# One-core two-layer trunk: order of the router's logits, the signal for the convolution's input, the last weight pieces and the output stores

## The chip, the cores and the metric

The kernel runs on one core of one Trainium2 chip, as a single launch. The metric is the device time of one execution in microseconds; of several executions the median is taken. TensorE (PE) multiplies matrices, VectorE (DVE) and ScalarE (ACT) work on rows and read PE's results from PSUM, GpSimd (POOL) helps in one stage, and SyncE (SP) issues most transfers.

## The reference

Input `x` is 256 tokens of 1024 float32. Two layers each add a mixer and then a mixture of experts:

```
x = x + diff_attention(rms_norm(x)) ; x = x + hier_moe(rms_norm(x))      # layer 0
x = x + conformer_conv(rms_norm(x)) ; x = x + hier_moe(rms_norm(x))      # layer 1
```

`hier_moe` computes 4 group logits and 32 expert logits per token, picks the best group, then the best two of its eight experts, and adds `weight * (silu(t @ w_gate[e]) * (t @ w_up[e])) @ w_down[e]` for these two. The weights of one expert are three matrices of 2 MB (1024x512, 1024x512, 512x1024), so both layers together read 192 such matrices, 402 MB. `conformer_conv` is a product 1024 to 2048, a gate, a depthwise convolution of 31 taps, a layer norm and a product 1024 to 1024.

## The kernel before, in words

Tokens are split in two tiles of 128 (`NT = 2`). All weights go through one ring of nine SBUF buffers of 2 MB (`RING`). SP issues the pieces in one fixed order; `load` waits on `piece_used` until the piece nine places earlier has been used. So nothing but this order and the use of the pieces decides when a transfer may start. PE counts up `piece_used` at the last matmul of each piece (or ACT and DVE wait for that count, through `up_at` and `down_at`, which turn an expert into a place in the order).

Four phases follow each other: attention, experts of layer 0, convolution, experts of layer 1. Between two phases stands a norm. For the router phases it is in `join` on DVE: for each tile the mixer's result is added to `x`, ACT takes the sum of squares and the root (`norm` on ACT, L816 and L819), DVE scales the rows into `h` (`normalise`, L1079 and L1080), PE transposes them in two halves (`turn_rows`, L369), and DVE (`turned_in`, L1088) and for the last half ACT (L825) bring them into `hT` with the gain.

`experts(l)` on PE then does this: transposes of tile 0; when called back by `turn_rows`, `start_from_zero` for PSUM banks 0 and 1 (a product with zeros that opens the accumulation, L604); transposes of tile 1; the logits of tile 0 and then of tile 1 (L619: 8 matmuls each, 36 columns wide, each with a new 128x128 weight load); `start_from_zero` for banks 2 and 3; six `keep_awake` matmuls (L376), whose result nobody reads. DVE's `route` waits for both tiles' logits and picks the experts (L1299 to L1332). PE waits for `picked` and counts (L628 on), gathers the rows of the chosen tokens by matmul (L652) and starts on the experts. A float32 matmul stands in the trace as two MATMUL rows, so 8 matmuls are 16 rows.

Per expert PE does gate, up (L665) and down (L696) products of 64 rows; ACT takes the silu (L1010), DVE multiplies (L1430), PE transposes the hidden rows (`turn_hidden`, L675), ACT copies them out (`hidden_out`, L1014), and after the down product ACT copies the result out (`down_out`, L1021). Every second expert the pair is added to the four PSUM banks of the output (`combine`, L707). The order of pieces is gate e+1, down e, up e+1; at the end it is gate 31, down 30, up 31, down 31, and PE and ACT have the same order. After the last `combine`, DVE adds the four banks to `x` (L1490), two adds of 512 columns per tile, each tile when its two banks are complete. One memset (L1509) then signals `x_ready` by 4 at once. A part for experts with more than 64 tokens stands between, under `If(late > SLOTS)`; the trace has none of its instructions.

Before the convolution, ACT's squares of tile t wait for `x_ready`, and they are written over `h[:, t]`. As the convolution's parameters lie in `h[:, 1]` until PE has transposed them (L504 to L508), ACT's squares of tile 1 also wait for `params_turned`. PE runs `keep_awake(8)` ahead of these transposes. GpSimd loads the output bias once `x_ready` is 4 (L1538).

At the very end SP waits for `x_ready[4]` and issues two stores of 512 KB (L349).

Of the kernel before, what the change touches and what calls it, by code (L numbers as in the profile page):

```python
# [91 lines left out]
def build(nc, x_in, consts_in, p, out):  # L92
# [7 lines left out]
    with ctx:  # L100
# [158 lines left out]
        def up_at(l, e):  # L259
            return 3 * e + (MOE_BASE[l] + 1)  # L260

        def down_at(l, e):
            return 3 * e + (MOE_BASE[l] + 3) if not (isinstance(e, int) and e == EXPERTS - 1) else MOE_BASE[l] + 95
# [6 lines left out]
        def _(sp):  # L270
# [21 lines left out]
            def load_moe(l):  # L292
# [11 lines left out]
                load(at + 1, down_src(l, EXPERTS - 2))  # L304
                load(at + 2, up_src(p["moe_w_up"], l, EXPERTS - 1))
# [41 lines left out]
            sp.wait_ge(x_ready[4], 4)  # L347
            for t in range(NT):
                sp.dma_start(out[0, t * P:(t + 1) * P, :], x[:, t, :]).then_inc(out_stored, 16)  # L349
            sp.wait_ge(out_stored, 16 * NT)  # L350
# [7 lines left out]
        def _(pe):  # L358
# [13 lines left out]
            def keep_awake(n):  # L372


                for _ in range(n):
                    pe.matmul(psum[:, 7, 0:T], ones, con[:, 0:T], start=True, stop=True)  # L376
# [123 lines left out]
            def convolution():  # L500
                keep_awake(8)
# [8 lines left out]
                mm.then_inc(C["params_turned"], 1)  # L510
                turn_rows(2)
                all_turned(2, 1)
# [85 lines left out]
            def experts(l):  # L598
# [8 lines left out]
                def start_first_tile():  # L607

                    pe.wait_ge(m["zero"], 1)
                    start_from_zero((0, 1))  # L610

                turn_rows(2 * l + 1, start_first_tile)
                if l == 0:
                    pe.wait_ge(params_loaded, PARAM_DMAS * 16)

                for t in range(NT):
                    all_turned(2 * l + 1, t)
                    for c in range(KC):
                        mm = pe.matmul(psum[:, 5, 64 * t:64 * t + CHOICES], hT[:, c, t * P:(t + 1) * P],  # L619
                                       router_w[:, l, c, :], start=(c == 0), stop=(c == KC - 1))  # L620
                    mm.then_inc(m["logits"], 1)
                start_from_zero((2, 3))
# [78 lines left out]
                def combine(pair, last=False):  # L701
# [3 lines left out]
                    for t in range(NT):  # L705
# [4 lines left out]
                        if last or t == NT - 1:  # L710
                            mm.then_inc(m["combined"], 1)
# [47 lines left out]
                down(e - 1, False, at + 1, 0)  # L759
                up(at + 2, 0, rows_in, bank, 256)  # L760
# [8 lines left out]
                with pe.If(late > SLOTS):  # L769
                    with pe.Fori(0, EXPERTS) as e:  # L770
                        pe.wait_ge(m["ov_added"], 4 * e + 1)
                        for f in range(FC):
# [12 lines left out]
                            mm.then_inc(m["ov_freed"], 1)  # L785

# [8 lines left out]
        def _(act):  # L795
# [7 lines left out]
            def norm(ph):  # L803
# [4 lines left out]
                for t in range(NT):  # L808
                    if ph > 0:
                        act.wait_ge(x_ready[ph], 2 * (t + 1))  # L810
                        if ph == 2 and t == 1:
                            act.wait_ge(C["params_turned"], 1)
# [3 lines left out]
                    nc.scalar.activation(h[:, t].rearrange("q c k -> q (c k)"), x[:, t, :], ACT.Square,  # L816
# [180 lines left out]
            def experts(l):  # L997
# [44 lines left out]
                hidden_out(EXPERTS - 2)  # L1042
                down_out(EXPERTS - 2, 0)
                silu(EXPERTS - 1, both_bank(EXPERTS - 1))
# [5 lines left out]
                with act.If(late > SLOTS):  # L1050
                    with act.Fori(0, EXPERTS) as e:
                        for f in range(FC):
                            act.wait_ge(m["ov_gu"], FC * e + f + 1)
                            nc.scalar.activation(ovf["silu"], psum[:, 4, 0:T], ACT.Silu).then_inc(m["ov_silu"], 1)

# [3 lines left out]
            experts(1)  # L1059


        @block.vector
        def _(dve):
# [29 lines left out]
            def norm(ph):  # L1093
                for t in range(NT):
                    normalise(ph, t)
# [310 lines left out]
            def experts(l):  # L1406
# [102 lines left out]
                V.memset(st["gp"], 0.0).then_inc(x_ready[2 * l + 2], 4)  # L1509
# [112 lines left out]
```

## Time and profile before

| | us |
|---|---|
| median of 3 runs (1239.48 to 1245.2) | 1243.82 |
| the profiled execution's own time | 1245.31 |
| its span in the profile | 1243.6 |
| PE busy | 1171.5 (94%) |
| DVE busy | 302.6 (24%) |
| ACT busy | 260.9 (21%) |
| POOL busy | 47.5 (4%) |
| ring transfers L276: 435.15 MB on its queue | 84.5% of 16 engines' span |
| mean TensorE clock granted (1 is 2.4 GHz) | 0.986 |

Matmuls are pipelined and the profile models their ends, so PE's 94% is not a limit by itself. Rows of the timeline and of the chain begin with a start and a duration in microseconds. The clock column is 1.00 at 2.4 GHz and 0.50 at 1.2 GHz.

### The profile page before, as it was taken

What the parts mean: (1) busy time and instruction counts of PE and PEld (TensorE: products, weight loads), DVE (VectorE), ACT (ScalarE), POOL (GpSimd) and SP (SyncE); (2) the same over time, 40 slices, a digit from 0 to 9 for tenths busy, and PEclk for the clock granted to TensorE, in tenths of its full rate; (3) what the DMA queues carried; (4) which work ended last, traced back from release to release, by engine and by line L of the source; (5) the groups of instructions that cost most, each with busy time, mean ns of one, the idle gap of its engine ahead of it and who ended that gap; (6) DMA issues with size and microseconds to landing.
All of it is one profiled execution on the core that took longest, in us unless ns stands there. A gap on an engine that the chain in (4) does not pass through costs nothing.

```text
span 1243.6 us, 19289 instructions
## 1 busy us (share of the span) xinstructions
PE 1171.5 (94%) x8018; PEld 666.0 (54%) x8018; DVE 302.6 (24%) x780; ACT 260.9 (21%) x609; POOL 47.5 (4%) x51
## 2 busy tenths in 40 slices
PE   6998999999999999999979999999999999998997
PEld 3444567555555544444448855755555555444443
DVE  3365343111111111111127943411111111111111
ACT  2256420111111111111123651011111111111111
POOL 0000000020000000000003800000000000000000
PEclk9999989999999999999999998999999999999999
DMA  9893116999999999999999233499999999999995
GB/s 333 270 351 127 67 69 236 419 405 428 426 427 430 429 426 429 428 429 430 428 394 371 107 136 136 143 418 427 428 427 427 429 427 428 429 428 429 429 427 212
DMA packets 54306, 436.57 MB, mean 351 GB/s; under 512 B 16240, under 2 KB 16592, under 8 KB 29680
## 3 DMA queue, kind: packets, MB, share of 16 engines
q1 hardware_dynamic: 53584, 435.15, 84.5%
q8 instruction: 37, 0.61, 0.2%
q0 software_dynamic: 672, 0.71, 0.2%
q14 instruction: 13, 0.11, 0.0%
HBM read 434.79 MB, written 1.05 MB: 350 GB/s over the span
## 4 chain that ended last, share of the span: by engine, by line
PE 73%; DMA 23%; ACT 2%; DVE 1%; issue 1%; SPq 0%; ACTq 0%; DVEq 0%
PE psum L665 27%; DMA ring<-in_moe_w_up 19%; PE psum L696 12%; PE psum L707 7%; PE psum L466 6%; PE psum L545 5%; DMA ring<-in_moe_w_down 3%; PE psum L652 2%; PE psum L486 2%; PE psum L590 2%; PE psum L675 2%; PE psum L619 1%; PE psum L376 1%; DMA ring<-in_diff_w_in 1%; PE psum L393 1%
## 5 line engine op out<-in xcount | busy, mean ns | idle before, releaser
L665 PE MATMUL psum<-ring,scratch 128*64 128x256 f32 x4096 | 477.0, 381 | 23.9 <-DMA ring<-in_moe_w_gate 14.4
L665 PEld LDWEIGHTS psum<-ring,scratch 128*64 128x64 f32 x4096 | 285.1, 137 | 196.4 <-issue 54.0
L696 PE MATMUL psum<-ring,scratch 128*64 128x512 f32 x1024 | 231.3, 593 | 9.5 <-DMA ring<-in_moe_w_down 9.0
L1430 DVE TENSOR_TENSOR scratch<-scratch,psum 128x256 f32<-128x256 f32 x64 | 38.4, 600 | 535.0 <-ACT scratch L1010 535.0
L696 PEld LDWEIGHTS psum<-ring,scratch 128*64 128x64 f32 x1024 | 73.1, 137 | 131.2 <-issue 123.4
L1021 ACT ACTIVATE scratch<-psum 64x512 f32<-64x512 f32 x128 | 75.6, 591 | 316.6 <-PE psum L696 315.0
L707 PE MATMUL psum<-scratch,router_w 128*128 128x512 f32 x256 | 118.4, 605 | 2.8 <-ACT scratch L1021 2.8
L466 PE MATMUL psum<-ring,hT 128*128 128x512 f32 x192 | 86.7, 603 | 0.8 <-DMA ring<-in_diff_w_in 0.8
L1014 ACT ACTIVATE scratch<-psum 128x256 f32<-128x256 f32 x64 | 24.5, 383 | 267.1 <-PE psum L675 267.1
L707 PEld LDWEIGHTS psum<-scratch,router_w 128*128 128x128 f32 x256 | 46.0, 189 | 61.9 <-issue 61.9
L1010 ACT ACTIVATE scratch<-psum 128x256 f32<-128x256 f32 x64 | 24.5, 383 | 185.3 <-PE psum L665 185.3
L1436 DVE COPY router_w<-psum 128x256 f32<-128x256 f32 x32 | 13.5, 423 | 189.4 <-PE psum L683 189.4
L545 PE MATMUL psum<-hT,ring 128*128 128x256 f32 x256 | 58.2, 391 | 1.3 <-DVE hT L1088 1.3
L466 PEld LDWEIGHTS psum<-ring,hT 128*128 128x128 f32 x192 | 36.1, 194 | 41.6 <-issue 40.3
L545 PEld LDWEIGHTS psum<-hT,ring 128*128 128x128 f32 x256 | 50.3, 197 | 9.4 <-DVE hT L1088 1.7
L675 PEld LDWEIGHTS psum<-con,scratch 128*64 128x64 f32 x1024 | 41.2, 138 | 10.3 <-DVE scratch L1430 1.9
L1255 DVE SCALAR_TENSOR_TENSOR psum<-scratch,psum 128x256 f32<-128x256 f32 x112 | 44.6, 482 | 0.1
L675 PE MATMUL psum<-con,scratch 128*64 128x64 f32 x1024 | 41.0, 222 | 1.5 <-DVE scratch L1430 1.5
L1548 POOL TENSOR_TENSOR h<-h 128x512 f32<-128x512 f32 (+1 forms) x30 | 37.1, 1235 | 34.4 <-ACT h L950 30.4
L652 PE MATMUL psum<-scratch,h 128*128 128x128 f32 x256 | 31.9, 279 | 1.6 <-DVE scratch L1441 1.6
L652 PEld LDWEIGHTS psum<-scratch,h 128*128 128x128 f32 x256 | 30.0, 192 | 6.1 <-issue 4.0
L486 PE MATMUL psum<-ring,scratch 128*128 128x512 f32 x64 | 30.9, 628 | 1.0 <-ACT scratch L869 0.8
(186 smaller groups left out, 651.1 us busy)
## 6 DMA issues: line engine op xcount, KB each, us to landing
ring<-in_moe_w_gate SPq DMA_DIRECT2D x64, 2048.0 KB, 26.9
ring<-in_moe_w_up SPq DMA_DIRECT2D x64, 2048.0 KB, 28.9
ring<-in_moe_w_down SPq DMA_DIRECT2D x64, 2048.0 KB, 29.4
ring<-in_diff_w_in SPq DMA_DIRECT2D x6, 2048.0 KB, 19.6
ring<-in_conv_w_in SPq DMA_DIRECT2D x4, 2048.0 KB, 31.9
ring<-in_diff_w_out SPq DMA_DIRECT2D x2, 2048.0 KB, 16.4
ring<-in_conv_w_out SPq DMA_DIRECT2D x2, 2048.0 KB, 21.0
x<-in_x SPq DMA_DIRECT2D x2, 512.0 KB, 4.5
```

What stands on the lines that cost most here:

```text
L466: mm = pe.matmul(psum[:, n % 2, :], hT[:, c, (n % 2) * P:(n % 2 + 1) * P], w[:, c, :], start=(c == 0), stop=(c == KC - 1))
L486: mm = pe.matmul(psum[:, 2 * t + n, :], att["qk"][:, t, (4 * half + c) * P:(4 * half + c + 1) * P], w[:, c, n * 512:(n + 1) * 512], start= ...
L545: mm = pe.matmul(psum[:, j, gate * T:(gate + 1) * T], w[:, c, j % 4 * P:(j % 4 + 1) * P], hT[:, c, :], start=(c == 0), stop=(c == KC - 1))
L652: mm = pe.matmul(psum[:, bank, (c - c0) * P:(c - c0 + 1) * P], h[:, t, c, :], moe["sel"][:, FILLS[n][0], t, :], start=(t == 0), stop=(t == ...
L665: mm = pe.matmul(psum[hf * SLOTS:(hf + 1) * SLOTS, bank, col:col + 256], rows_in[:, c, :], w[:, c, hf * 256:(hf + 1) * 256], start=(c == 0 ...
L675: mm = pe.matmul(psum[at, 6, f * SLOTS:(f + 1) * SLOTS], moe["hid"][:, f, :], ident[:, at], start=True, stop=True)
L696: mm = pe.matmul(psum[hf * SLOTS:(hf + 1) * SLOTS, 5, :], moe["hidT"][:, f, :], w[:, f, hf * 512:(hf + 1) * 512], start=(f == 0), stop=(f ...
L707: mm = pe.matmul(psum[:, 2 * hf + t, :], moe["combT"][l][:, t * P:(t + 1) * P], moe["outs"][:, hf * 512:(hf + 1) * 512], start=False, stop ...
L1021: nc.scalar.activation(moe["outs"][odd * SLOTS:(odd + 1) * SLOTS, hf * 512:(hf + 1) * 512], psum[hf * SLOTS:(hf + 1) * SLOTS, 5, :], ACT.C ...
L1255: ins = V.scalar_tensor_tensor(out=dst, in0=src, scalar=weight, in1=acc, op0=ALU.mult, op1=ALU.add)
L1430: V.tensor_tensor(moe["hid"].rearrange("q c k -> q k c"), moe["silu"].rearrange("q (k c) -> q k c", c=FC), psum[:, bank, 256:512].rearrang ...
L1548: nc.gpsimd.tensor_tensor(conv["acc"][:, both, :], conv["acc"][:, both, :], conv["prod"][:, n % 3, both, :], ALU.add).then_inc(C["pool_ste ...
```

## The change

Five things are edited.

- In `experts(l)` on PE the logits of tile 0 move to between the transposes of tile 0 and of tile 1. Of the zero products for banks 2 and 3, one stands before the logits of tile 1 and one after.
- The last adds to `x` wait for their bank alone (`combined` now counts each bank of the last pair) and signal `x_ready` by 1 each. The memset that signalled 4 is gone. Every engine's overflow part ends with its own wait inside the `If`.
- At the convolution's start the squares go to a free part of `hT`, so ACT doesn't wait for `params_turned`; DVE's scaling of tile 1 does. `keep_awake(8)` becomes 4 ahead of the parameters' transposes, 3 before the rows' and 2 after.
- The last four weight pieces are gate 31, up 31, down 30, down 31, in the order of loading, on PE and on ACT (`silu(31)` before `down_out(30)`).
- The output is stored by ACT's queue in four transfers of 256 KB, each as soon as its 512 columns are ready.

```diff
         def up_at(l, e):
-            return 3 * e + (MOE_BASE[l] + 1)
+            return 3 * e + (MOE_BASE[l] + 1) if not (isinstance(e, int) and e == EXPERTS - 1) else MOE_BASE[l] + 93
         def down_at(l, e):
-            return ... if not (isinstance(e, int) and e == EXPERTS - 1) else MOE_BASE[l] + 95
+            return ... if not (isinstance(e, int) and e >= EXPERTS - 2) else MOE_BASE[l] + 64 + e
...
                 load(at, up_src(p["moe_w_gate"], l, EXPERTS - 1))
-                load(at + 1, down_src(l, EXPERTS - 2))
-                load(at + 2, up_src(p["moe_w_up"], l, EXPERTS - 1))
+                load(at + 1, up_src(p["moe_w_up"], l, EXPERTS - 1))
+                load(at + 2, down_src(l, EXPERTS - 2))
                 load(at + 3, down_src(l, EXPERTS - 1))
...
-            sp.wait_ge(x_ready[4], 4)
-            for t in range(NT):
-                sp.dma_start(out[0, t * P:(t + 1) * P, :], x[:, t, :]).then_inc(out_stored, 16)
-            sp.wait_ge(out_stored, 16 * NT)
...
             def convolution():
-                keep_awake(8)
+                keep_awake(4)
...
                 mm.then_inc(C["params_turned"], 1)
+                keep_awake(3)
                 turn_rows(2)
+                keep_awake(2, 3)
                 all_turned(2, 1)
...
-                turn_rows(2 * l + 1, start_first_tile)
-                if l == 0:
-                    pe.wait_ge(params_loaded, PARAM_DMAS * 16)
-                for t in range(NT):
+                def logits(t):
                     all_turned(2 * l + 1, t)
+                    if l == 0 and t == 0:
+                        pe.wait_ge(params_loaded, PARAM_DMAS * 16)
                     for c in range(KC):
                         mm = pe.matmul(psum[:, 5, 64 * t:64 * t + CHOICES], ...)
                     mm.then_inc(m["logits"], 1)
-                start_from_zero((2, 3))
+                def first_tile():
+                    pe.wait_ge(m["zero"], 1)
+                    start_from_zero((0, 1))
+                    logits(0)
+                turn_rows(2 * l + 1, first_tile)
+                start_from_zero((2,))
+                logits(1)
+                start_from_zero((3,))
                 keep_awake(6)
...
-                        if last or t == NT - 1:
-                            mm.then_inc(m["combined"], 1)
+                            if last:
+                                mm.then_inc(m["combined"], 1)
+                    if not last:
+                        mm.then_inc(m["combined"], 1)
...
                 up(at, 0, rows_in, bank, 0, {KC // 2: lambda: turn_hidden(e - 1)})
-                down(e - 1, False, at + 1, 0)
-                up(at + 2, 0, rows_in, bank, 256)
+                up(at + 1, 0, rows_in, bank, 256)
+                down(e - 1, False, at + 2, 0)
                 turn_combine(EXPERTS // 2 - 1, both_bank(e - 1))
                 turn_hidden(e)
                 down(e, True, at + 3, 0)
...
# ScalarE
-                        if ph == 2 and t == 1:
-                            act.wait_ge(C["params_turned"], 1)
-                    nc.scalar.activation(h[:, t]..., x[:, t, :], ACT.Square,
+                    unread = hT[:, 0:4]... if ph == 2 else h[:, t]...
+                    nc.scalar.activation(unread, x[:, t, :], ACT.Square,
...
                 hidden_out(EXPERTS - 2)
+                silu(EXPERTS - 1, both_bank(EXPERTS - 1))
                 down_out(EXPERTS - 2, 0)
-                silu(EXPERTS - 1, both_bank(EXPERTS - 1))
...
+            for t in range(NT):
+                for hf in range(2):
+                    act.wait_ge(x_ready[4], 2 * t + hf + 1)
+                    cols = slice(hf * 512, (hf + 1) * 512)
+                    act.dma_start(out[0, t * P:(t + 1) * P, cols], x[:, t, cols]).then_inc(out_stored, 16)
+            act.wait_ge(out_stored, 16 * NT * 2)
...
# VectorE
             def norm(ph):
                 for t in range(NT):
+                    if ph == 2 and t == 1:
+                        dve.wait_ge(C["params_turned"], 1)
                     normalise(ph, t)
...
                 for t in range(NT):
-                    dve.wait_ge(m["combined"], EXPERTS // 2 + t)
                     for hf in range(2):
+                        dve.wait_ge(m["combined"], EXPERTS // 2 + 2 * t + hf)
                         cols = slice(hf * 512, (hf + 1) * 512)
-                        ins = V.tensor_tensor(x[:, t, cols], x[:, t, cols], psum[:, 2 * hf + t, :], ALU.add)
-                link(ins)
+                        V.tensor_tensor(x[:, t, cols], x[:, t, cols], psum[:, 2 * hf + t, :], ALU.add).then_inc(
+                            x_ready[2 * l + 2], 1)
                 with dve.If(late > SLOTS):
+                    dve.wait_ge(x_ready[2 * l + 2], 4)
...
-                V.memset(st["gp"], 0.0).then_inc(x_ready[2 * l + 2], 4)
```

## Rows read from the trace of the kernel before

**Rows 1.** Windows: busy time of each engine, then granted clock, DMA share, GB/s.

```profile
180.00:200.00 20.00, 20.00 (x153) 15.80 (x152) 11.11 (x47) 2.54 (x6) 0.00 (x0) 0.99 0.25 90
...
1200.00:1220.00 20.00, 18.46 (x147) 9.90 (x145) 2.21 (x5) 2.33 (x5) 0.00 (x0) 1.00 1.01 430
```

**Rows 2.** Chain of waits: start, duration in us, what; router of layer 1, then experts.

```profile
767.38 6.44 PE psum L619 x32
...
777.39 2.83 PE psum L376 x12
780.23 0.56 PE psum L628 x4
...
1167.88 40.29 DMA ring<-in_moe_w_up
```

**Rows 3.** Timeline of the router of layer 1: start, duration, engine, line, count.

```profile
762.55 1.88 PE L604 MATMUL psum<-scratch 128*128 128x512 f32 x4
...
763.08 1.28 DVE L1088 TENSOR_TENSOR hT<-psum,norm_gain 128x512 f32<-128x512 f32 x2
...
766.29 1.09 PE L369 MATMUL psum<-con,h 128*128 128x128 f32 x8 [1.86 <-DVE h L1080]
...
767.48 1.14 ACT L825 ACTIVATE hT<-psum,norm_gain 128x128 f32<-128x128 f32 x4 [2.81 <-PE psum L369]
...
773.86 0.23 DVE L1299 TENSOR_TENSOR scratch<-psum,router_b 128x72 f32<-128x72 f32 x1 [5.57 <-PE psum L619]
...
778.35 0.23 DVE L1332 TENSOR_TENSOR scratch<-scratch 128x64 f32<-128x64 f32 x1
```

**Rows 4.** Window of the logits' line L619 alone: PE, PEld, clock, DMA share.

```profile
767.20:767.50 0.30, 0.28 (x4) 0.30 (x4) 1.00 0.89 382
```

**Rows 5.** Windows with the granted clock: convolution's first matmuls, router, last combine.

```profile
653.30:658.80 5.50, 5.50 (x14) 4.47 (x15) 4.12 (x3) 1.37 (x2) 0.00 (x0) 0.55 1.03 407
659.00:665.00 6.00, 6.00 (x30) 5.28 (x29) 1.53 (x4) 0.47 (x1) 0.00 (x0) 1.00 1.05 427
767.80:777.30 9.50, 9.50 (x34) 7.43 (x34) 3.51 (x17) 2.52 (x7) 0.00 (x0) 0.50 0.09 39
1232.55:1233.88 1.33, 0.00 (x0) 0.00 (x0) 0.00 (x0) 1.18 (x2) 0.00 (x0) 1.00 0.00 0
```

**Rows 6.** Timeline from the last adds of layer 0 to the convolution.

```profile
642.00 1.28 DVE L1490 TENSOR_TENSOR x<-x,psum 128x512 f32<-128x512 f32 x2 [0.43 <-PE psum L707]
...
643.66 1.06 ACT L816 ACTIVATE h<-x 128x1024 f32<-128x1024 f32 x1 [3.98 <-DVE stat L1509]
...
643.93 0.58 POOL L1538 DMA_DIRECT2D scratch<-in_conv_b_out  x1 [387.94 <-DVE stat L1509]
...
645.27 1.46 PE L376 MATMUL psum<-con 128*128 128x256 f32 x6 [1.15 <-issue]
...
647.58 1.06 ACT L816 ACTIVATE h<-x 128x1024 f32<-128x1024 f32 x1 [2.44 <-PE psum L508]
...
650.67 1.25 PE L369 MATMUL psum<-con,h 128*128 128x128 f32 x8 [2.17 <-DVE h L1080]
...
653.26 15.02 PE L545 MATMUL psum<-hT,ring 128*128 128x256 f32 x57 [1.34 <-DVE hT L1088]
```

**Rows 7.** Timeline of the kernel's end.

```profile
1223.07 1.21 ACT L1021 ACTIVATE scratch<-psum 64x512 f32<-64x512 f32 x2 [4.78 <-PE psum L696]
...
1228.87 3.65 PE L696 MATMUL psum<-ring,scratch 128*64 128x512 f32 x16 [0.53 <-issue]
...
1237.62 1.28 DVE L1490 TENSOR_TENSOR x<-x,psum 128x512 f32<-128x512 f32 x2 [0.43 <-PE psum L707]
...
1239.29 0.82 SPq L349 DMA_DIRECT2D out<-x  x2
```

**Rows 8.** The stores' line L349: from issue to landing.

```profile
DMA to landing us min/median/max: 2.6/3.1/3.6
```

**Rows 9.** DMA issues: the output bias, size and time to landing.

```profile
scratch<-in_conv_b_out POOLq DMA_DIRECT2D x1, 512.0 KB, 8.2
```

More of the change, by code:

```diff
@@ L259, in up_at @@
         def up_at(l, e):
-            return 3 * e + (MOE_BASE[l] + 1)
+            return 3 * e + (MOE_BASE[l] + 1) if not (isinstance(e, int) and e == EXPERTS - 1) else MOE_BASE[l] + 93
         def down_at(l, e):
-            return 3 * e + (MOE_BASE[l] + 3) if not (isinstance(e, int) and e == EXPERTS - 1) else MOE_BASE[l] + 95
+            return 3 * e + (MOE_BASE[l] + 3) if not (isinstance(e, int) and e >= EXPERTS - 2) else MOE_BASE[l] + 64 + e
         def both_bank(e):
@@ L370, in turn_rows, with keep_awake @@
                     mm.then_inc(rows_turned[ph], 1)
-            def keep_awake(n):
+            def keep_awake(n, bank=7):
                 for _ in range(n):
-                    pe.matmul(psum[:, 7, 0:T], ones, con[:, 0:T], start=True, stop=True)
+                    pe.matmul(psum[:, bank, 0:T], ones, con[:, 0:T], start=True, stop=True)
             def all_turned(ph, t):
@@ L605, in start_from_zero @@
                                   skip_group_check=True)
-                def start_first_tile():
-                    pe.wait_ge(m["zero"], 1)
-                    start_from_zero((0, 1))
-                turn_rows(2 * l + 1, start_first_tile)
-                if l == 0:
-                    pe.wait_ge(params_loaded, PARAM_DMAS * 16)
-                for t in range(NT):
+                def logits(t):
                     all_turned(2 * l + 1, t)
+                    if l == 0 and t == 0:
+                        pe.wait_ge(params_loaded, PARAM_DMAS * 16)
                     for c in range(KC):
@@ L785, in experts @@
                             mm.then_inc(m["ov_freed"], 1)
+                    pe.wait_ge(m["ov_added"], 4 * EXPERTS + 1)
             pe.wait_ge(identity_loaded, 16)
@@ L810, in norm @@
                         act.wait_ge(x_ready[ph], 2 * (t + 1))
-                        if ph == 2 and t == 1:
-                            act.wait_ge(C["params_turned"], 1)
                     else:
                         act.wait_ge(x_loaded[t], 16)
-                    nc.scalar.activation(h[:, t].rearrange("q c k -> q (c k)"), x[:, t, :], ACT.Square,
+                    unread = hT[:, 0:4].rearrange("q c k -> q (c k)") if ph == 2 else h[:, t].rearrange("q c k -> q (c k)")
+                    nc.scalar.activation(unread, x[:, t, :], ACT.Square,
                                          accum_out=st["ss"][:, t:t + 1]).then_inc(squares, 1)
@@ L1054, in experts @@
                             nc.scalar.activation(ovf["silu"], psum[:, 4, 0:T], ACT.Silu).then_inc(m["ov_silu"], 1)
+                    act.wait_ge(m["ov_added"], 4 * EXPERTS + 1)
             attention()
@@ L1533, in overflow @@
                                 "o q f -> q (o f)")).then_inc(m["ov_loaded"], 16)
+                    pool.wait_ge(m["ov_added"], 4 * EXPERTS + 1)
             def convolution():
```

## The prediction

> **What bounds the kernel now.** I read the windows first, for the share of the transfer engines. Late in a layer's experts it is 1.01 at 430 GB/s; just before a layer's experts it is 0.25 [rows 1]. So the weights run as one unbroken stream through most of each layer, and the stream can't begin until PE uses its first pieces, because the ring of nine is full by then. The chain of waits says the same: in the experts of layer 1 it passes over transfers, one of them 40.29 us long [rows 2]. The reader is to see two things in this. Within the experts PE's speed doesn't matter. But whatever brings PE's first expert product forward frees the first buffer earlier, and moves the whole stream and the layer's end by the same amount. The stages that count one for one are therefore the router, the convolution with its norm, and the last microseconds. I read these as timelines.
>
> **Router, both layers.** Before: tile 1's transposes start at 766.29, PE having stood still for 1.86 us [rows 3]. All 32 rows of logits follow, 6.44 us on the chain, and PE is still in `keep_awake` until the count begins at 780.23 [rows 2]. Most of this is at 1.2 GHz: the clock column reads 0.50 from 767.80 to 777.30 [rows 5].
> After: the zero products end at 762.55 + 1.88 = 764.43, and tile 0's `hT` is ready at 763.08 + 1.28 = 764.36 [rows 3], so tile 0's logits start at about 764.45. At 2.4 GHz four logits rows took 0.30 us, so 0.075 each, with their weight loads filling the window; I take 0.10 [rows 4]; 16 rows make 1.65 with the last one's end. They end at 766.1, before the wait that ends at 766.29, so tile 1's transposes are not delayed. ACT's copy begins 1.19 later and takes 1.14 [rows 3], to 768.62; one zero product (0.94, half of 1.88) lies beside it. Tile 1's logits run from 768.75 to 770.4. DVE began `route` at 773.86 and ended the picks at 778.35 + 0.23, 4.72 later [rows 3]; now it begins at 770.45 and ends at 775.2. PE meanwhile does the other zero product and 12 `keep_awake` rows of 0.22 (2.83 for 12 on the chain, part of it at half speed) [rows 2], to 774.0, and waits for 1.3 us. The count starts at 775.3 instead of 780.23 [rows 2]: 4.9 us per layer. What is late next is DVE's picking.
> This holds if the clock stays up. The clock fell after PE had stood still for 1.86 us in the router [rows 3, 5] and 2.17 us before the convolution [rows 6]; it stayed at 1.00 through 1.33 us of standing still at the last combine [rows 5]. The new wait of 1.3 us is nearest to that row. But behind it come three microseconds of small counting products, and one layer's dip may come. A dip costs half of its length if PE sets the pace: half of 5.5 us is 2.8 [rows 5]. Lower bound per layer: logits of tile 1 at half speed (3.3 instead of 1.65), the zero product and `keep_awake` at half speed (1.88 + 5.2) give 779.1 and a gain of 1.1. Upper bound 4.9. I take the full 4.9 twice less one dip: 9.8 - 2.8 = 7.0 for both layers. In layer 0 the same sequence stands in the trace around 169 us, and the wait on the router's parameters that moves with tile 0's logits was over long before.
> The Trainium skill (TensorE: Matmul & The Clock Gate, Part 1) says that the number of slow matmuls of one kernel changes from run to run. By that rule the dip may appear in one execution and not in the next; it is the reason to weigh the all-clear case as a rival below, and the rows here, from one execution, can't show it.
>
> **The convolution's start.** Before: the last adds end at 642.00 + 1.28 = 643.28 and ACT begins the squares at 643.66. PE's last six `keep_awake` rows start at 645.27 after a gap of 1.15 which nothing in the profile explains, and the parameters' transposes come behind them; only then does ACT start on tile 1 (647.58). Tile 1's transposes start at 650.67 and the first convolution product at 653.26, 2.59 later [rows 6].
> After: the last add ends 0.64 earlier, at 642.64, as it is one of two that no longer wait for each other. ACT's squares of tile 0 begin with the first tile's adds at 641.0 and those of tile 1 at 642.7; both roots are done by 644.4. PE does 8 rows of `keep_awake` (to 643.8), has the 1.15 gap or not, and transposes the parameters by 645.7 (0.76 for them). (The parameters' share is what lies between 645.27 + 1.46 and 647.58.) DVE scales tile 1 after that: of the 3.09 from ACT's start on tile 1 to its transposes the squares and the root take 1.5, the scaling 1.55 [rows 6], so to 647.25. PE: 6 rows of `keep_awake` to 647.0, tile 0's transposes (some 0.85 before the next can follow) to 647.85, then tile 1's at once. With ACT's copy as in the router they need 2.4 to the first product, as the last half is the longest step: 650.3. That is 3.0 us earlier. If the gap goes away it is 4.1; if `keep_awake` and transposes stack up by half a microsecond more it is 2.5.
> Then the clock. In 653.30 to 658.80 PE did 14 rows at a clock of 0.55, in the next 6 us 30 rows at 1.00 [rows 5]. 14 rows at the faster pace take 2.8 us, so 2.7 are lost. Now PE works from the last combine to the product with pauses near 1 us only, and those rows should run at 2.4 GHz: 2.8 with the last 0.1 before 653.30. Bounds 0 and 2.8; I take 2.8, as the wait of 2.17 us is what goes. Sum 5.8 us. PE works without a break in the product that follows (57 rows in 15.02 us) [rows 6], so this isn't lost to another engine there. GpSimd's bias transfer goes out at about 643.0 in place of 643.93 and needs 8.2 us [rows 6, 9]: it lands at 651.2, just behind the product's start. DVE's bias adds wait for it, and the cover is the product's first results; if that cover failed it would cost 1 us.
>
> **The last pieces.** Transfers arrive at the same times, only up 31 and down 30 change places. Before, down 31 started at 1228.87 [rows 7], after silu, multiply, transposes and copy of expert 31. Now down 30 is the product ahead of it, and ACT's two copies (1.21) [rows 7] and the hidden copy (0.4) lie between: 1226.5 + 0.05 + 1.21 + 0.45 = 1228.2, a gain of 0.6 in layer 1. In layer 0 the piece itself lands near that time, so 0. Bounds -0.2 (ACT's copies now exposed) and 0.9; I take 0.6 for both.
>
> **The end.** The last add ends at 1237.62 + 0.64 = 1238.26 instead of 1238.90, and the memset goes: ACT issues the last store at 1238.35 and not 1239.29 (SP's first) or some 0.4 later (its second) [rows 7]. The two stores of 512 KB landed after 2.6 and 3.6 [rows 8]; the second shared the engines with the first. The last 256 KB has three stores ahead of it that began 0.6 or more earlier. I take 2.6, landing at 1240.95 against 1239.7 + 3.6 = 1243.3: 2.3 us. Bounds: 3.6 to landing gives 1.3, 2.0 gives 2.9. Nothing is queued behind these issues on ACT.
> The Trainium skill (DMA: Bandwidth & Descriptors, Bandwidth) advises transfers of 1 MiB or more and speaks against four of 256 KB. If each paid its start by itself, one after the other, the last of four at 2.6 would land at 1236 + 10.4 = 1246.4, 3 us later than now, and the sum would be 5.4 us worse; the two stores in the trace, however, overlapped.
>
> **Not costing anything.** Squares written to `hT` are the same instruction. The waits inside `If(late > SLOTS)` are never reached. The counts of `combined` are on matmuls that run anyway.
>
> **The sum.** 7.0 + 5.8 + 0.6 + 2.3 = 15.7 us. The profiled execution took 1245.3 (span 1243.6), so 1229.6; the median before is 1.5 lower, so 1228. Sum of the lower bounds: 2.2 + 2.5 + 0 - 0.2 + 1.3 = 5.8, or 1238; of the upper ones: 9.8 + 4.1 + 2.8 + 0.9 + 2.9 = 20.5, or 1223.
>
> **Rivals.**
> - *The half clock stays.* Logits are narrow, and PE at 100% busy in 767.80 to 777.30 didn't bring the clock back [rows 5]. If a dip comes in both routers and at the convolution: 2 x (4.9 - 2.8) + 3.0 + 0.6 + 2.3 = 10.1, about 1234. Against it: the long waits that preceded each dip are filled. 0.20.
> - *No dip at all*, all else as forecast: 18.5, 1225. 0.15.
> - *The stream is bound from an earlier point*, so the routers and the convolution only wait for their pieces: what is left is the end, 2.9, 1241. For it: the share of 1.01. Against it: the 0.25 before the experts [rows 1]. 0.06.
> - *Slower.* The new wait of 1.3 us behind `keep_awake` and the small counting products put PE at 1.2 GHz just as it gathers and starts the first experts, and it stays there. Until the stream is unbroken PE sets the pace, and half of that time is lost. It decides from 16 us of added half-speed loss over both layers, that is 16 us of half clock in each layer. With 20 us in each: 20 - 15.7 = 4 slower, 1248, and with more than 23 in each over 0.5% slower. Against it: the longest low stretch seen is 9.5 us [rows 5], and it ended under steady products. 0.02.
> The forecast itself has 0.57.
>
> **Numbers.** 0.5% is 6.2 us and is about what a measurement of this kernel can tell from none. Faster: all but the third rival and the last, and a bit off for the bounds' lower end: 0.91. Same 0.07, slower 0.02. Range 1222 to 1236: the third rival and the tails stay out.
>
> **What would show it.** Router: L619 in two groups of 16 rows, one ahead of tile 1's transposes; the count 9 us after them (13.9 before), with a wait of PE on DVE's pick ahead of it; clock 1.00 throughout. Convolution: first L545 row 8.4 us after the last add of `x` begins, against 11.3, and the first 30 rows in some 7 us. Experts: the stream's length unchanged, its start earlier. End: last store issued 0.1 after the last add, 2.6 to landing. The forecast fails if the clock is 0.50 in the count or the gathers, or if the time from the count to the last down product grows by what the router gained.

## The result, and the profile after

The changed kernel took 1228.3 us (median of 6 runs, 1227.67 to 1232.19), the kernel before, in the same session, 1244.39 us (6 runs, 1239.48 to 1246.97). The ratio is 0.9892, with an interval of 0.9868 to 0.9916. Run again later beside other kernels it took 1228.46 us against 1242.71, ratio 0.989 (0.9857 to 0.9924). The forecast was 1228 us.

The profiled execution took 1228.04 us, its span is 1225.8 us and its mean clock 0.996; before these were 1245.31, 1243.6 and 0.986. The two profiles laid side by side, as starts in us worked out from the timelines, with "changed, 2nd" the later profile of the same kernel:

| start of | before | changed | gained so far | changed, 2nd |
|---|---|---|---|---|
| tile 1's transposes, layer 0 | 168.72 | 164.62 | 4.1 | 166.94 |
| first expert product, layer 0 | 190.47 | 185.02 | 5.5 | 187.34 |
| down 31, layer 0 | 633.25 | 626.94 | 6.3 | 630.15 |
| first convolution product | 653.26 | 646.16 | 7.1 | 647.43 |
| first sigmoid of the convolution | 662.93 | 653.34 | 9.6 | 654.61 |
| tile 1's transposes, layer 1 | 766.29 | 756.73 | 9.6 | 758.01 |
| first expert product, layer 1 | 788.04 | 773.84 | 14.2 | 778.30 |
| down 31, layer 1 | 1228.87 | 1213.86 | 15.0 | 1219.76 |
| end of the span | 1243.6 | 1225.8 | 17.8 | 1231.7 |

The first line is not the change: nothing is edited ahead of it but the order of the logits, of which only tile 0's stand before it. The before profile has a stretch of half clock in attention from 119.0 us, and the first profile of the changed kernel has none there. These two rows are windows of that stretch, of before and then of after (columns as in [rows 1]):

```profile
119.00:125.80 6.80, 6.54 (x22) 3.73 (x22) 2.14 (x7) 4.14 (x12) 0.00 (x0) 0.50 0.15 65
```

```profile
119.00:125.80 6.80, 6.03 (x28) 3.47 (x30) 3.01 (x11) 4.46 (x18) 0.00 (x0) 1.00 0.00 0
```

At most half of the 6.8 us is explained by that. The second profile of the changed kernel has no half clock there either and reaches the line 2.3 us later than the first. `e2_conv` below, with the old router order, reaches it at 164.25, sooner than either. So I put 13.7 of the 17.8 us between the two profiles down to the change, and 4.1 to how these two executions happened to differ.

**Router.** Timeline of layer 1 after; it answers to [rows 3]:

```profile
752.97 1.88 PE L602 MATMUL psum<-scratch 128*128 128x512 f32 x4
...
754.83 1.98 PE L610 MATMUL psum<-router_w,hT 128*128 128x36 f32 x16
...
756.73 1.09 PE L365 MATMUL psum<-con,h 128*128 128x128 f32 x8
...
757.66 1.02 PE L602 MATMUL psum<-scratch 128*128 128x512 f32 x2
757.92 1.14 ACT L828 ACTIVATE hT<-psum,norm_gain 128x128 f32<-128x128 f32 x4 [2.83 <-PE psum L365]
...
759.21 1.95 PE L610 MATMUL psum<-router_w,hT 128*128 128x36 f32 x16 [0.52 <-ACT hT L828]
...
761.19 0.23 DVE L1311 TENSOR_TENSOR scratch<-psum,router_b 128x72 f32<-128x72 f32 x1 [2.46 <-PE psum L610]
...
765.97 0.62 PE L629 MATMUL psum<-con,scratch 128*32 128x128 f32 x4 [1.28 <-DVE scratch L1344]
```

The reader is to see that L610 (L619 before) stands in two groups of 16, that the 1.86 us of standing still ahead of the transposes is gone, and that the count begins 9.24 us after them, behind a wait of 1.28 us on DVE's picking. Before it was 13.9.

**Clock.** Windows after (they answer to [rows 5]): the router of layer 1, then the two stretches of half clock that are left.

```profile
753.00:776.00 23.00, 21.19 (x140) 16.60 (x140) 13.73 (x50) 6.60 (x15) 0.00 (x0) 1.00 0.25 92
...
176.20:183.00 6.80, 6.80 (x27) 6.13 (x27) 1.65 (x9) 0.00 (x0) 0.00 (x0) 0.50 0.00 0
640.50:643.90 3.40, 3.40 (x15) 2.94 (x14) 1.68 (x2) 0.00 (x0) 0.00 (x0) 0.50 1.05 393
```

Layer 1's router runs through at 1.00. In layer 0 the clock falls behind the new wait and stays at 0.50 for 6.8 us, in the gathers. The prediction had asked for 1.00 throughout, and had named 0.50 in the gathers as a sign against it.

**Convolution's start.** Timeline after; it answers to [rows 6]:

```profile
631.99 3.67 PE L708 MATMUL psum<-scratch,router_w 128*128 128x512 f32 x8 [1.40 <-ACT scratch L1024]
...
635.50 1.89 PE L372 MATMUL psum<-con 128*128 128x256 f32 x8
...
635.70 0.69 DVE L1502 TENSOR_TENSOR x<-x,psum 128x512 f32<-128x512 f32 x1 [0.17 <-PE psum L708]
...
639.32 0.37 PE L502 MATMUL psum<-con,h 124*128 124x124 f32 x2 [1.75 <-issue]
...
639.83 2.35 PE L372 MATMUL psum<-con 128*128 128x256 f32 x6
...
641.97 2.85 PE L365 MATMUL psum<-con,h 128*128 128x128 f32 x16
...
646.00 2.36 DVE L1236 TENSOR_TENSOR x<-x,scratch 128x1024 f32<-128x1024 f32 x2 [0.36 <-DMA scratch<-in_conv_b_out]
...
646.16 7.14 PE L543 MATMUL psum<-hT,ring 128*128 128x256 f32 x32 [0.48 <-issue]
```

The unexplained gap has grown from 1.15 to 1.75 us and stands between the parameters' transposes. The rows behind it run at half clock (641.97: 16 rows in 2.85 us). The first 32 rows of the product take 7.14 us, where the first 14 alone took 5.5 before [rows 5].

**End.** Timeline after, and how long the stores of L1068 took to land; they answer to [rows 7, 8]:

```profile
1213.86 3.65 PE L697 MATMUL psum<-ring,scratch 128*64 128x512 f32 x16 [0.78 <-DMA ring<-in_moe_w_down]
...
1220.76 2.91 ACTq L1068 DMA_DIRECT2D out<-x  x4
...
1222.61 0.69 DVE L1502 TENSOR_TENSOR x<-x,psum 128x512 f32<-128x512 f32 x1 [0.17 <-PE psum L708]
...
DMA to landing us min/median/max: 2.0/2.1/2.5
```

The last add ends at 1223.30 and the span 2.5 us later.

### The profile page after: what moved, and what is told of

The parts are those of the page before. It is cut to its first block, busy times and chain, and to the rows that moved or that the text cites. A ratio compares the mean times of both kernels' runs of the same rounds, so it can differ in the third digit from the quotient of the medians.

```text
span 1225.8 us, 19293 instructions
## 1 busy us (share of the span) xinstructions
PE 1159.9 (95%) x8020; PEld 658.8 (54%) x8020; DVE 303.6 (25%) x778; ACT 261.2 (21%) x609; POOL 48.7 (4%) x51
## 4 chain that ended last, share of the span: by engine, by line
PE 70%; DMA 26%; ACT 2%; DVE 1%; issue 1%; SPq 0%; ACTq 0%; DVEq 0%
PE psum L666 26%; DMA ring<-in_moe_w_up 19%; PE psum L697 11%; PE psum L708 7%; PE psum L462 6%; DMA ring<-in_moe_w_down 6%; PE psum L543 5%; PE psum L653 3%; PE psum L482 2%; PE psum L588 2%; PE psum L676 2%; DMA ring<-in_diff_w_in 1%; PE psum L372 1%; PE psum L610 1%; PE psum L389 1%
## 5 line engine op out<-in xcount | busy, mean ns | idle before, releaser
L1438 DVE COPY scratch<-scratch 128x512 f32 x64 | 27.3, 427 | 16.9 <-issue 13.0
```

Of the source, the lines that this page charges most:

```text
L1438: V.tensor_copy(moe["xw"][:, buf], moe["xg"][:, :, bass.ds(begin, SLOTS)]).then_inc(m["xw"], 1)
```

## The experiments

Times are medians with their ranges; each ratio is to the kernel before in the same session.

**One part at a time, on the kernel before.** `e1_logits` has only the router's order.

```diff
-                for t in range(NT): ... logits of tile t
-                start_from_zero((2, 3))
+                turn_rows(2 * l + 1, first_tile)      # zero products 0, 1 and logits(0) between the tiles
+                start_from_zero((2,)); logits(1); start_from_zero((3,))
```

> Only the router's part: tile 0's logits between the two tiles' transposes, one zero product ahead of tile 1's logits and one behind. My theory: 4.6 us per layer from the transposes of tile 1 to the count, less half of any half-clock stretch that falls into the count and the gathers; in time 6 to 9 us below the kernel before (ratio 0.993 to 0.995). Rival, the stream of weights absorbs it: under 2 us. Rival, the half clock only moves from the logits to the gathers in each execution: 3 us.

1237.83 us (1233.24 to 1241.89, 12 runs), ratio 0.9979 (0.9955 to 1.0002). Its profile shows the mechanism in full: the count 9.31 and 9.22 us after the transposes, no half clock in either router. The time says 2.6 us, at most 5.6, where such a pair of routers is 9.2 better than the profile of before. That misses the 6 to 9 us expected and is near the rival's 3.

`e2_conv` has only the signal per 512 columns, the squares in `hT` and `keep_awake` 4, 3, 2; the order of the logits is the old one.

```diff
-                keep_awake(8)
+                keep_awake(4) ... params turned ... keep_awake(3); turn_rows(2); keep_awake(2, 3)
-                    dve.wait_ge(m["combined"], EXPERTS // 2 + t)
+                        dve.wait_ge(m["combined"], EXPERTS // 2 + 2 * t + hf)
```

> Only the signal per 512 columns and the convolution's start, SP's two stores at the end kept. My theory: first convolution product 1 to 3 us earlier after the last combine than before, and its first 32 rows at full clock, together 3 to 4 us, plus 0.6 us at the end from the earlier signal; 4 us below before (ratio 0.997). Rival, the forecast's own 5.8 us and the gap in the changed kernel's profile was a chance: 6.4 us below. Rival, nothing because PE's stall there takes back what the signal gives: 1 us.

1233.36 us (1230.05 to 1237.98, 12 runs), ratio 0.9938 (0.9912 to 0.9964), 7.7 us (4.5 to 10.9), more than the 4 us expected; the rival with the forecast's own size (6.4) fits. The convolution started as forecast. Here is its timeline, and then its router of layer 1 with the window that has the clock:

```profile
637.76 0.69 DVE L1497 TENSOR_TENSOR x<-x,psum 128x512 f32<-128x512 f32 x1 [0.17 <-PE psum L709]
...
641.11 0.37 PE L506 MATMUL psum<-con,h 124*128 124x124 f32 x2 [1.48 <-issue]
...
643.02 1.91 PE L369 MATMUL psum<-con,h 128*128 128x128 f32 x16
...
646.27 14.05 PE L547 MATMUL psum<-hT,ring 128*128 128x256 f32 x64 [0.48 <-issue]
...
756.82 1.09 PE L369 MATMUL psum<-con,h 128*128 128x128 f32 x8 [1.86 <-DVE h L1085]
757.75 3.66 PE L621 MATMUL psum<-router_w,hT 128*128 128x36 f32 x32
...
766.22 0.62 PE L630 MATMUL psum<-con,scratch 128*32 128x128 f32 x4 [0.42 <-DVE scratch L1339]
...
760.00:780.00 20.00, 19.58 (x139) 15.71 (x140) 11.53 (x54) 3.18 (x8) 0.00 (x0) 1.00 0.07 14
```

The first product comes 8.51 us after the last add begins, as forecast (8.4). The last four rows were not foreseen. It is the old order, with the wait of 1.86 us in place, yet the clock stayed at 1.00, and the count began 9.40 us after the transposes. So at full clock the old order costs only 0.1 to 0.2 us more than the new one. What the new order takes away is the occasion for the clock to fall, and the clock didn't fall at it every time.

`e3_pieces` has only the order of the last pieces (as in the diff of the change).

> Only the last four pieces in the order gate, up, down, down. My theory: 0.55 us per layer in the profile, from the last up product of expert 30 to the last down product; 1.1 us in time, ratio 0.999. Rival, the last transfer sets the end and the order is worth nothing in layer 0: 0.5 us or less in the time.

1241.7 us (1236.61 to 1245.26, 12 runs), ratio 1.0 (0.9976 to 1.0023). In layer 1 of its profile down 31 starts 20.10 us after up 30, against 20.66 before and 20.11 in the changed kernel. In its layer 0 it is 20.82 us, later than the 20.69 before, because PE has to wait for the piece of down 30, which now comes one place later:

```profile
611.00 3.67 PE L665 MATMUL psum<-ring,scratch 128*64 128x256 f32 x32 [0.79 <-DMA ring<-in_moe_w_up]
...
626.40 3.65 PE L696 MATMUL psum<-ring,scratch 128*64 128x512 f32 x16 [0.57 <-DMA ring<-in_moe_w_down]
...
631.82 3.65 PE L696 MATMUL psum<-ring,scratch 128*64 128x512 f32 x16 [0.78 <-ACT scratch L1014]
```

So the new order is not a gain each time. Nine profiles have it, 18 layers: in 12 the stretch took 20.09 to 20.19 us, and in 6, all with such a wait of 0.57 to 1.31 us, 20.82 to 21.56. Both layers of the changed kernel's second profile are among the six (21.20 and 21.56). Over all 18 it comes to 20.5, a gain of 0.2 us per layer, too small for the times.

**The clock's part of the router alone.** `e5_fill` is the kernel before with four unread matmuls where PE stood still between the two tiles; the order stays old.

```diff
+                    keep_awake(4)          # after start_from_zero((0, 1)), between the tiles' transposes
```

> The kernel before with four unread matmuls (8 rows, 1.7 us) in PE's wait between the two tiles' transposes; the logits stay where they were. My theory: the reordering is worth nothing by itself, only PE's wait is filled and the clock stays up; from tile 1's transposes to the count 9.3 to 9.6 us in each layer, against 13.9 with the half clock and 9.2 in the changed kernel; time as in the run with only the logits moved (1238, ratio 0.997). Rival, the order matters because tile 0's logits leave the path: 10.9 us or more to the count, time near that of the kernel before.

1240.6 us (1233.95 to 1245.88, 12 runs), ratio 0.999 (0.9967 to 1.0014). The count came 9.47 and 9.40 us after the transposes, as here in layer 1:

```profile
765.41 1.09 PE L369 MATMUL psum<-con,h 128*128 128x128 f32 x8
766.34 3.66 PE L620 MATMUL psum<-router_w,hT 128*128 128x36 f32 x32
...
774.80 0.62 PE L629 MATMUL psum<-con,scratch 128*32 128x128 f32 x4 [0.42 <-DVE scratch L1333]
```

So in the profile filling the wait alone gives nearly the whole router gain. Part of it is lost again: half clock came once behind the count (9.52 to the first product instead of 7.88), and from the last add to the first convolution product there are 11.79 us instead of 9.98. The time shows 1.2 us, at most 4.1. The rest of the difference goes with the clock of the other executions (see the part on the clock below).

**The changed kernel with one thing changed.** `e4_two_stores` stores with SP's two transfers of 512 KB, each when its tile is ready.

```diff
-                    act.dma_start(out[0, t * P:(t + 1) * P, cols], x[:, t, cols]).then_inc(out_stored, 16)
+                sp.wait_ge(x_ready[4], 2 * t + 2)
+                sp.dma_start(out[0, t * P:(t + 1) * P, :], x[:, t, :]).then_inc(out_stored, 16)
```

> The changed kernel with two stores of 512 KB by SP, one per tile, each as soon as its tile is ready. My theory: the size of the last store is what counts; from the last add's end to the span's end 1.0 to 1.5 us more than in the changed kernel (4 x 256 KB), time 1228.3 + 1.2. Rival, fewer and larger transfers are better: equal or below 1228.3. Rival, all of the gain at the end is the store of the first half: 0.3 us more.

1229.68 us (1224.66 to 1232.69, 6 runs), ratio 0.9905 (0.9868 to 0.9942). From the last add's end to the span's end it takes 3.0 us, where four stores take 2.5; 1.0 to 1.5 more had been expected. These rows are its last add and its stores' landing:

```profile
1225.90 0.69 DVE L1500 TENSOR_TENSOR x<-x,psum 128x512 f32<-128x512 f32 x1 [0.17 <-PE psum L712]
...
DMA to landing us min/median/max: 2.6/2.6/2.6
```

The times don't tell the two apart. The Trainium skill (DMA: Bandwidth & Descriptors, Bandwidth) advises at least 1 MiB per transfer, for the bandwidth. At this end the profiles bear out no loss from four smaller ones: the last of four 256 KB stores landed no later than 2.5 us after its issue, the last of two 512 KB stores after 2.6, and it is issued when the same last add is done.

`e6_awake9` has `keep_awake(9)` instead of 6 in the router, to fill the new wait of 1.3 us.

> The changed kernel with nine unread matmuls behind the logits in place of six (6 rows, 1.3 us more), to fill PE's new wait on DVE's picks. My theory: the half clock that fell into the count and gathers of one layer in two of the profiles (3.2 and 3.5 us from the count to the first expert product more than the usual 7.9) doesn't come any more: count to first product 7.9 in both layers, time 1 to 2 us below the changed kernel. Rival, the small counting products themselves bring it: still there in some layer. Rival, the matmuls delay the count: 0.2 to 0.5 us later.

1230.68 us (1229.13 to 1232.9, 6 runs), ratio 0.9923 (0.9899 to 0.9948). Both layers reach the first expert product 7.88 us after the count, at full clock. What was gained there, 3.2 us in layer 0, was lost again at the convolution, 12.47 us after the last add instead of 9.77, and at the end. From the last combine's start to the span's end there are 8.41 us instead of 6.90, and one of the four stores took 3.5 us to land, where in the changed kernel's two profiles none took more than 2.5 and 2.7:

```profile
DMA to landing us min/median/max: 2.1/2.5/3.5
```

`e8_attention` and `e10_all`, which have `keep_awake(9)` too, show the same end, 8.35 and 8.59 us with a slowest store of 3.5 and 3.8. Why more unread matmuls in PE's program go with a slower last store is open.

`e7_no_if` leaves out the part for experts with more than 64 tokens, which these inputs never enter: on PE, ACT, DVE and GpSimd the load of its flag into a register and the branch go, and on all but DVE the wait for that flag too.

```diff
-                late = pe.value_load(flag_i[0:1, l:l + 1], min_val=0, max_val=T)
-                with pe.If(late > SLOTS):
-                    ...
```

> The changed kernel without the part for experts with more than 64 tokens (never entered here) and without its branches on all engines. Theory: PE's gap ahead of the convolution's parameter transposes (1.15 us before, 1.75 in the changed kernel), in which it waits for nothing the profile shows, follows from jumping over that part; without it the gap is under 0.3 us and the convolution's first product comes 0.7 to 1.5 us earlier after the last combine. Rival, the gap is from elsewhere (a semaphore that the profile doesn't show): it stays. Time 1 us below the changed kernel, or the same.

1226.92 us (1225.1 to 1230.86, 6 runs), ratio 0.9895 (0.9869 to 0.992). The gap at the convolution's start is gone:

```profile
636.14 0.25 PE L500 MATMUL psum<-con,h 40*128 40x40 f32 x1
636.32 0.43 PE L502 MATMUL psum<-con,h 124*128 124x124 f32 x2
...
641.53 18.80 PE L543 MATMUL psum<-hT,ring 128*128 128x256 f32 x86 [0.47 <-issue]
```

The product starts 6.32 us after the last add, against 7.84 in the second profile of the changed kernel, which has no half clock there either. So the gap belongs to what was left out around the branch. Whether the flag's load or the jump itself makes it, this run doesn't tell.

`e8_attention` is `e6_awake9` with four more unread matmuls in attention's last rounds. `e9_early_params` is the changed kernel with the parameters' transposes ahead of PE's branch, behind layer 0's last combine, and without the `keep_awake(3)` behind them. `e10_all` has the edits of both. `e11_changed` is the changed kernel again.

> As the run with nine unread matmuls, and four more in the attention phase where PE waits twice for ScalarE (1.45 and 0.78 us) just ahead of the half clock at about 118 us in four of six profiles. Theory: that stretch goes too, tile 1's transposes of layer 0 start at 164.3 in every execution instead of 164.3 to 168.7; median 2 us below the changed kernel and a smaller spread. Rival, the matmuls delay the attention's chain by 0.3 to 1 us and save nothing.

1228.92 us (1227.8 to 1231.45, 6 runs), ratio 0.9913 (0.9888 to 0.9937). Tile 1's transposes of layer 0 start at 164.27, with no half clock in attention. Its six runs have the highest mean clock of all versions, 0.999 against 0.996 in the changed kernel, and are no faster. The gap is now 3.48 us:

```profile
628.39 3.67 PE L714 MATMUL psum<-scratch,router_w 128*128 128x512 f32 x8 [1.39 <-ACT scratch L1030]
635.55 1.96 PE L372 MATMUL psum<-con 128*128 128x256 f32 x5 [3.48 <-issue]
```

> The changed kernel with the convolution parameters' transposes moved ahead of PE's branch over the overflow part, right behind the last combine of layer 0 and into PSUM bank 6 (the rows' third transposes go to bank 2), and without the three unread matmuls behind them. Theory: PE's gap behind the branch ends 7.1 to 7.5 us after the last combine's start whatever stands there, so work that DVE waits for has to stand ahead of it; from DVE's last add to the convolution's first product 6.3 us, as without the branch, against 9.8 in the changed kernel's profile and 8.1 in its sister's with two stores; time 1.5 to 3.5 us below the changed kernel. Rival, a longer standing of PE brings the half clock and takes 1.7 to 3 us back: no faster than the changed kernel.

1228.63 us (1224.73 to 1232.34, 6 runs), ratio 0.99 (0.9863 to 0.9936). The first convolution product starts 6.61 us after the last add, 1.2 sooner than in the second profile of the changed kernel. The median doesn't show it.

> The same on top of the run with the attention fill and nine unread matmuls in the router. Theory: no half clock from the attention to the convolution but perhaps one behind the branch, 7.9 us from count to first product in both layers; 3 to 5 us below the changed kernel. Rival: the added instructions lengthen PE's gap (3.5 us with them) and the clock falls in the convolution's first products: 1 to 2 us below.

1228.67 us (1226.46 to 1230.3, 6 runs), ratio 0.9892 (0.9858 to 0.9926). The same unread matmuls in attention as in `e8_attention`, and tile 1's transposes start at 166.73. Layer 1's count is 9.55 us ahead of the first product, so half clock came back for 3.4 us in spite of `keep_awake(9)`.

> The changed kernel again, beside the two above. Theory: 1228 to 1230; whichever of its profile's half-clock stretches (count of layer 0, convolution's start) was there the first time may be elsewhere now, while from tile 1's transposes to the count it is 9.2 to 9.3 us in both layers. Rival, the stretches come back at the same places: they belong to the instructions and not to the execution.

1228.46 us (1226.07 to 1233.44, 6 runs). Its two stretches of half clock, as windows:

```profile
178.40:185.20 6.80, 6.80 (x27) 6.13 (x26) 1.76 (x9) 0.00 (x0) 0.00 (x0) 0.50 0.00 0
768.90:775.70 6.80, 6.80 (x24) 6.01 (x25) 2.01 (x10) 0.12 (x1) 0.00 (x0) 0.50 0.00 0
```

Both routers have it here; in the first profile only layer 0's had. The convolution's start has none, and its gap is 1.49 us.

No version was measurably better than the changed kernel. The lowest median, of `e7_no_if`, leaves work out.

## Why the prediction was right, and where it was off

**Router, forecast 7.0.** The list of steps held: the count 9.2 to 9.3 us after the transposes in all nine profiles with the new order (forecast 9), a wait of 1.28 where 1.3 was expected, 16 rows of logits in 1.95 us rather than 1.65. Half clock did return behind that wait, as was allowed for. The first pair of profiles gives 1.35 and 4.64, 6.0 together. The step that was mis-sized is "twice less one dip". Six profiles have the new order with six `keep_awake`: the two of the changed kernel, `e1_logits`, `e4_two_stores`, `e7_no_if` and `e9_early_params`. In 8 of their 12 routers count to first product took longer than 7.88 (9.5 with 3.4 us of half clock, 11.1 with 6.8), on average 3.5 us for both layers together, not 2.8. And of the six old-order routers (before, `e3_pieces`, `e2_conv`) one shows no fall, 9.40 instead of 13.9, so the 4.5 us between them weren't always there to be won; that is 1.5 for both layers. 9.2 - 3.5 - 1.5 = 4.2 us, and this lies within what `e1_logits` gave in time, 2.6 and at most 5.6.

**The clock over many executions.** A profile shows one execution, but each run's mean clock was taken. Over the 57 runs of the kernel before that stood beside the experiments it lies between 0.984 and 0.995, and the time goes with it: 1246.1 us on average at 0.985 (9 runs), 1234.2 at 0.995 (4 runs), or 1.2 us per 0.001. The profile of before, with 0.986, took longer than most of them. The averages are 0.989 for the kernel before, 0.992 for `e1_logits` and for `e5_fill`, 0.994 for `e2_conv` and 0.996 for the changed kernel (12 runs). From these the clock's part can be estimated: some 8 of the change's 14 us, and some 4 each in `e1_logits` and `e5_fill`, where the profiles alone promise 9.

**Convolution's start, forecast 5.8.** From the last add's end to the first sigmoid there are 19.65 us before, 16.95 after, 15.0 in `e2_conv` and in the second profile of the changed kernel; the last add itself ends 0.6 earlier. That is 3.3 in the first pair and 5.2 otherwise. In parts: the product's first rows gave 2.5 (9.67 to 7.18 from first product to sigmoid; forecast 2.8), the start 0.8 or 2.7 (forecast 3.0). The step that missed in the first profile is "PE has the 1.15 gap or not": it has 1.75, the clock falls behind it, and 2.85 + 2.35 us stand for what takes 1.91 + 1.56 at full clock. The cover for the bias transfer held in the form given: DVE waited for it, 0.36 us and in the second profile 2.04, PE did not, and the first sigmoid came 7.18 us after the first product both times.

**Last pieces, forecast 0.6.** In the first pair 0.55 in layer 1, and as much in layer 0, which was put at nothing: 20.69 us from up 30 to down 31 before and 20.15 after. In the second profile both layers lost, 0.5 and 0.9 us, as PE waited 0.95 and 1.31 us for down 30. The prediction took transfers as arriving in time for the changed places; that held in 12 of 18 layers, and the gain is 0.2 per layer over all of them.

**End, forecast 2.3.** From the start of the last combine to the span's end 9.69 us before, 6.90 after: 2.8, the upper bound being 2.9, and 6.90 again in the second profile. The stores landed 2.5 us or less after their issue (2.7 in the second profile), where 2.6 was taken, and the issues took 0.36 us each without delaying them.

**The sum.** Forecast 15.7. The first pair of profiles holds 13.7 of the change: routers 6.0, layer 0's stream and last pieces 0.9, convolution 3.3, layer 1's stream and last pieces 0.8, end 2.8. The medians differ by 16.1 us in the first session and by 14.3 in the later one (ratio 0.989, 13.7). The forecast of 1228 is met with terms that are 1.0 too large at the routers (2.8 on average over the profiles) and 2.5 at the convolution (0.6 in the others), and in the first session with a kernel before that ran 1.7 to 3.4 us longer than in the later ones (medians 1241.0 to 1242.7). That the median came out at 1228 to the microsecond is therefore in part luck. The parts measured alone are 2.6 + 7.7 + 0. `e2_conv` has 0.9 of the end's 2.8 in it already (8.78 us from last combine to the span's end), so with the other 1.9 they make 12.2.

**Rivals.** The stream bound from an earlier point falls: what was gained ahead of the experts arrived at down 31 whole (5.5 became 6.3, 14.2 became 15.0), though the stream's length varies by itself between 440.0 and 441.8 us in layer 1. Slower falls: the longest half clock behind the count was 6.8 us per layer, where 16 were needed. "The half clock stays" is partly true in every profile of the changed kernel, for 10 to 14 us in all instead of 34 before, and in the second profile in both routers; "no dip at all" was reached in both routers by `e1_logits`, `e6_awake9` and `e8_attention`; the latter two are no faster than the changed kernel, for the gap and the end described there.

The Trainium skill (TensorE: Matmul & The Clock Gate, Part 1) says that the number of slow matmuls of one kernel, counted at its start, changes from run to run. The traces agree, in the middle of this kernel: the two profiles of the changed kernel have half clock at 176.2 and 640.5 in one, and at 178.4 and 768.9 in the other. With that goes the spread of the times: 1232.6 to 1247.5 for the kernel before over the sessions, 1226.1 to 1233.4 for the changed one.

Left open: why attention ends between 164.1 and 169.8 us with the same code. Half clock at 118 us goes with the later times (166.7 and above), but three profiles without it have 166.7 to 167.0 as well, `e10_all` with its added matmuls among them. And the gain of 1.2 and 1.5 us from taking the gap away (`e9_early_params`, `e7_no_if`) isn't told from nothing by the times. Nor is it shown what sets the length of the gap and the slower end with `keep_awake(9)`.

## What to carry to other kernels

Look at the granted clock ahead of pricing a reordering. Here more than half of the value lay in PE's short waits of 1.9 and 2.2 us, behind which the products often ran at 1.2 GHz. One profile shows only one throw: take a second one of the same kernel, and compare the mean clock over its runs, before half clock or a gain of half a microsecond is entered as fixed. Work that others wait for is better placed ahead of the branch than behind it (1.2 us in the profile of `e9_early_params`, not visible in its times). Unread matmuls that keep the clock up weren't free: with them the gap behind the branch was longer, and with `keep_awake(9)` so was the end.

## What the runs showed of the hardware

PE's gap at the convolution's start goes with the branch over the overflow part (with the flag's wait and load ahead of it), and it ends 7.0 to 7.3 us after the last combine's start in all twelve profiles that have it. It begins earlier where unread matmuls were added in the routers or attention: it is 1.15 to 1.75 us long in the eight profiles without them (1.15 before, 1.75 and 1.49 in the changed kernel), 2.72 to 3.48 in the four with them (2.72 in `e6_awake9`, 2.81 in `e10_all`, 3.13 in `e5_fill`, 3.48 in `e8_attention`), and absent in `e7_no_if`. No run tested whether their number or their place does it. The Trainium skill (Runtime: NRT & Kernel Launch, Instruction fetch mechanics) says that a taken branch whose target is outside the window of instructions at hand makes the engine wait while the target's page is fetched. The runs agree in what can be seen, the place and its going when the branch goes; the fetch itself shows in no row here, and the load of the flag is not excluded.

Half clock came in stretches of 3.4, 6.8 and 10.2 us. It mostly followed waits of PE, but not all of them: the 1.86 us in the old router was followed by it five times of six. In `e10_all` it came at 768.0, within the small counting and gathering products, with no wait of PE behind the 0.53 us at 758.13.
